# Moving the weighting matmuls ahead of the score matmuls, and interleaving K and V gathers, in the paged decode stage of a hybrid decoder

## The chip, the cores and the metric

The kernel runs on one core of one Trainium2 chip. The metric is the device time of one execution in microseconds: 3216.91 us before the change, the median of 3 runs (3211.47 to 3229.54).

## The reference, cut to what matters

The reference is one inference step of a hybrid decoder, for a prompt of 2048 tokens and for 8 decode entries of 4 new tokens each. The change touches only one part of the decode side: stick-breaking attention over the paged cache (8192 past tokens per entry, 64 pages of 128 keys, 8 heads of 64).

```python
def _stick_breaking(q, k, v, q_pos, k_pos, bias):
    z = jnp.einsum('bqhd,bkhd->bhqk', q, k).astype(jnp.float32) / math.sqrt(HEAD_DIM)
    z = z + bias.astype(jnp.float32)[None, :, None, None]
    mask = (k_pos[None, :] < q_pos[:, None])[None, None]
    log_1m = jnp.where(mask, jax.nn.log_sigmoid(-z), 0.0)
    rest = lax.cumsum(log_1m, axis=3, reverse=True) - log_1m
    a = jnp.where(mask, jnp.exp(jax.nn.log_sigmoid(z) + rest), 0.0)
    return jnp.einsum('bhqk,bkhd->bqhd', a.astype(v.dtype), v)
...
        k_past = cache_k_sb[i][page_table].reshape(dec_b, past, N_HEADS_SB, HEAD_DIM)
        v_past = cache_v_sb[i][page_table].reshape(dec_b, past, N_HEADS_SB, HEAD_DIM)
        k_all = jnp.concatenate([k_past.astype(ka.dtype), ka], axis=1)
        v_all = jnp.concatenate([v_past.astype(va.dtype), va], axis=1)
        o_sb = _stick_breaking(qa, k_all, v_all, pos_s, kpos_s, sb_bias[i])
```

Everything is float32. The K and V caches that this part has to read are 2 x 134 MB.

## The kernel before, in words

`build` runs seven stages one after the other: two projections, stick-breaking and dilated attention of the prompt, `stick_breaking_sample` (the stage of the change), dilated attention of the sample, and the merge. Names of tiles in this stage begin with `sbs_`.

**Blocks.** The stage works in 32 blocks (`N`), 4 for each decode entry (`NSB`), from the newest keys to the oldest. A block is 16 pages, and comes in as 4 gathers of K and 4 of V. A gather brings 128 rows of 2048 float32, 1 MiB, through an indirect DMA that GpSimd issues (line 1500). K and V have a ring of 8 such slots each (`k_ring`, `v_ring`), so two blocks.

**What is done to a block n.** `turn_page` (line 1734): PE transposes each of the 16 pages of K in 4 matmuls, into one of 4 PSUM banks (`sbs_ps_T`). A copy takes each bank to `sbs_kT`: the even pages on ACT (line 1655), the odd ones on DVE (line 1572). `score` (line 1779): 16 matmuls of queries by `sbs_kT` into `sbs_Z`; it waits for all 16 copies. Then the softmax-free weights: `exp` on ACT (1660), `cut` on DVE (1577), `ln` on ACT (1664), `softplus` on DVE (1581), `scan` on DVE (1590), `offset` on PE (1743, 1746), `argument` on DVE (1605), `weights` on ACT (1668), `turn_weights` on PE (1752), `copy_weights` on ACT (1674). `weigh` (line 1767): 16 matmuls of the weights by V into `sbs_O`. At the end of each entry there are a `mask` on DVE, `pick_rows` on PE (1787) and one more matmul for the new tokens (1764).

**Order.** Each engine's order is written out by hand, software-pipelined by one block. Iteration n of PE (lines 1789 to 1810) turns pages 0 to 7 of block n+1, does `offset(n)`, turns pages 8 to 11, does `turn_weights(n)`, turns pages 12 to 15, and ends with `score(n+1)` and then `weigh(n)`. ACT and DVE begin iteration n with `exp(n)` and with the copy of page 1, and put `cut`, `ln`, `softplus` and `scan` between the copies. Page 4 and later wait for a bank to be copied, and the copies of a block wait for the score of the block before.

**Gathers.** GpSimd issues in order. A gather of K waits until the chunk 8 gathers earlier in its ring has been turned (`k_turned`), one of V until the block two earlier has been weighed (`av_done`). In the loop from line 1505 the 4 gathers of K of block n stand before the 4 of V of block n-1.

Of the kernel before, what the change touches and what calls it, by code (L numbers as in the profile page):

```python
# [1388 lines left out]
def stick_breaking_sample(nc, t, held, paged_loaded):  # L1389
# [5 lines left out]
    NC = 4  # L1395
    GP = 4
# [3 lines left out]
    N = DEC_B * NSB  # L1400
    RING = 2 * NC
# [4 lines left out]
    with ctx:  # L1406
# [18 lines left out]
        k_ring = m.sb("k_ring", [P, RING, GP, W])  # L1425
        v_ring = m.sb("v_ring", [P, RING, GP, W])
# [26 lines left out]
        k_loaded = m.sems("k_loaded", RING)  # L1453
        v_loaded = m.sems("v_loaded", RING)
        k_turned = m.sem("k_turned")
# [15 lines left out]
        av_done = m.sem("av_done")  # L1471
# [21 lines left out]
        @block.gpsimd  # L1493
        def _(pool):
            pool.wait_ge(rows_step, 2)

            def gather(q, pages, ring, loaded):
                b, s, j = q // (NC * NSB), q // NC % NSB, q % NC
                at = GROUPS * b + GROUPS - NC * s - (j + 1)
                pool.indirect_dma_start(ring[:, q % RING, :, :].rearrange("p g c -> p (g c)"), None,  # L1500
                                        pages[0].rearrange("n (s g) h d -> (n s) (g h d)", g=GP),
                                        bass.IndirectOffsetOnAxis(ap=rows[:, at:at + 1], axis=0)) \
                    .then_inc(loaded[q % RING], 16)

            for n in range(N + 1):
                if n < N:
                    for q in range(NC * n, NC * n + NC):
                        if q >= RING:
                            pool.wait_ge(k_turned, GP * (q - RING + 1))
                        gather(q, t["cache_k_sb"], k_ring, k_loaded)  # L1510
                if n > 0:
                    if n > 2:
                        pool.wait_ge(av_done, n - 2)
                    for q in range(NC * n - NC, NC * n):
                        gather(q, t["cache_v_sb"], v_ring, v_loaded)

        @block.vector
        def _(dve):
# [189 lines left out]
        def _(pe):  # L1708
# [40 lines left out]
            def turn_weights(n):  # L1749
                pe.wait_ge(a_done, n + 1)  # L1750
                for i in range(GP):
                    tr = nc.tensor.transpose(AT[:, i * P:(i + 1) * P], a[:, :].rearrange("p (n g) -> p g n", g=GP)[:, i, :], ident[:, :])
                tr.then_inc(a_turned, 1)
# [29 lines left out]
            def pick_rows(b):  # L1783
                pe.wait_ge(o_masked, b + 1)
                if b > 0:
                    pe.wait_ge(row_copied, b)
                nc.tensor.matmul(R[0:DEC_S, :], pick[:, :], o_own[:, :], start=True, stop=True).then_inc(picked, 1)

            for n in range(-1, N):
                nxt = n + 1 < N  # L1790
                if nxt:
                    for x in range(8):
                        turn_page(n + 1, x)
                if n >= 0:
                    offset(n)
                if nxt:
                    for x in range(8, 12):
                        turn_page(n + 1, x)
                if n >= 0:
                    turn_weights(n)  # L1800
                if nxt:
                    for x in range(12, 16):
                        turn_page(n + 1, x)
                if n >= NSB and n % NSB == 0:
                    pick_rows(n // NSB - 1)
                if nxt:
                    score(n + 1)
                if n >= 0:
                    weigh(n)
            pick_rows(DEC_B - 1)  # L1810


# [855 lines left out]
```

## Time and profile before

| what | value |
|---|---|
| time, median of 3 runs | 3216.91 us |
| profiled execution: its own time | 3216.91 us |
| its span | 3215.0 us |
| PE busy | 2895.4 us, 90% of the span |
| DVE, ACT, POOL busy | 1647.1, 1463.3, 634.2 us |
| bytes moved by DMA | 574.13 MB, of them 348.22 MB on GpSimd's queue |
| the stage of the change | about 1879 us (first gather) to 2578 us |

The table is from the profile's page, its last line from the timeline. The stage is a fifth of the span. PE, PEld (weight loads), DVE, ACT and POOL (GpSimd) are the engines. Line numbers are those of the kernel before. In a timeline, the part in square brackets says how long the engine had been idle and what released it.

### The profile page before, as it was taken

Reading aid. Unit: us, or ns where it says so; the run is one execution under the profiler, and the core shown is the slowest. Engines: PE = TensorE matmul, PEld = TensorE weight load, DVE = VectorE, ACT = ScalarE, POOL = GpSimd, SP = SyncE. Lnnn points to the kernel's source line nnn. Section 1 sums busy time; section 2 is a strip of 40 time slices with the busy share of each in tenths; the row PEclk is TensorE's granted clock in tenths of the full one; section 3 lists DMA queues with packets and bytes.
Section 4 is the critical chain, followed back from the end, with each engine's and each line's share of the span. In section 5 each row is a group of like instructions: output and inputs, shape, how many; then the busy total and the mean of one; then the engine's idle time right before and its main releaser. Section 6 shows DMA issues by size and latency. Waiting matters only on the chain. (4 is left out here: it accounts for less than half of the span.)

```text
span 3215.0 us, 47096 instructions
## 1 busy us (share of the span) xinstructions
PE 2895.4 (90%) x17542; PEld 2089.5 (65%) x17542; DVE 1647.1 (51%) x2730; ACT 1463.3 (46%) x2578; POOL 634.2 (20%) x908
## 2 busy tenths in 40 slices
PE   7999989999999999998999938888888773799998
PEld 5888858887655555556888835555544441588887
DVE  2000032222787878786666635545555534666663
ACT  4221131111677877775655524545444423333332
POOL 0000001111222222220321253333333200000000
PEclk9999999999899999999999969988999986899999
DMA  6656765555201000104332279999999786433321
GB/s 205 210 201 214 241 200 192 187 196 186 86 8 34 7 27 1 43 4 104 99 81 61 63 272 402 409 400 390 383 409 413 293 330 223 131 104 104 104 84 41
DMA packets 209765, 574.13 MB, mean 179 GB/s; under 512 B 40096, under 2 KB 109184, under 8 KB 173728
## 3 DMA queue, kind: packets, MB, share of 16 engines
q0 software_dynamic: 45568, 348.22, 28.0%
q1 hardware_dynamic: 164000, 223.27, 21.1%
q8 instruction: 125, 2.05, 0.3%
q14 instruction: 72, 0.59, 0.1%
HBM read 494.67 MB, written 143.73 MB: 199 GB/s over the span
## 5 line engine op out<-in xcount | busy, mean ns | idle before, releaser
L1572 DVE COPY sbs_kT<-sbs_ps_T 128x512 f32<-128x512 f32 x256 | 270.6, 1085 | 302.9 <-PE sbs_ps_T L1734 298.1
L495 PE MATMUL proj_ps_G<-proj_w_hi,proj_xT_hi 128*128 128x512 f32 x1024 | 400.6, 391 | 1.6 <-DVE proj_xT_lo L352 1.6
L497 PE MATMUL proj_ps_G<-proj_w_lo,proj_xT_hi 128*128 128x512 f32 x1024 | 399.2, 390 | 0.0
L499 PE MATMUL proj_ps_G<-proj_w_hi,proj_xT_lo 128*128 128x512 f32 x1024 | 399.0, 390 | 0.0
L434 ACT ACTIVATE proj_out<-proj_ps_G,proj_stat 128x512 f32<-128x512 f32 (+1 forms) x136 | 93.4, 688 | 581.2 <-PE proj_ps_G L499 576.5
L1734 PE MATMUL sbs_ps_T<-held,sbs_k_ring 128*128 128x128 f32 x2048 | 279.7, 292 | 44.2 <-ACT sbs_kT L1655 36.6
L1655 ACT ACTIVATE sbs_kT<-sbs_ps_T 128x512 f32<-128x512 f32 x256 | 259.2, 1108 | 115.7 <-PE sbs_ps_T L1734 115.2
L1734 PEld LDWEIGHTS sbs_ps_T<-held,sbs_k_ring 128*128 128x128 f32 x2048 | 249.4, 153 | 87.4 <-issue 51.5
L703 POOL CAST sbp_sp_hi<-sbp_sp 128x512 fp32r<-128x512 f32 (+3 forms) x320 | 171.9, 551 | 484.2 <-DVE sbp_sp L751 484.0
L751 DVE SCALAR_TENSOR_TENSOR sbp_sp<-sbp_Z,sbp_el 128x512 f32<-128x512 f32 (+3 forms) x320 | 180.6, 606 | 116.5 <-ACT sbp_el L833 116.5
L495 PEld LDWEIGHTS proj_ps_G<-proj_w_hi,proj_xT_hi 128*128 128x128 f32 x1024 | 192.7, 188 | 41.3 <-DVE proj_xT_lo L352 1.8
L499 PEld LDWEIGHTS proj_ps_G<-proj_w_hi,proj_xT_lo 128*128 128x128 f32 x1024 | 192.7, 188 | 40.3
L497 PEld LDWEIGHTS proj_ps_G<-proj_w_lo,proj_xT_hi 128*128 128x128 f32 x1024 | 192.7, 188 | 39.5
L828 ACT ACTIVATE sbp_el<-sbp_Z 128x1024 f32<-128x1024 f32 (+3 forms) x160 | 143.9, 900 | 150.9 <-PE sbp_Z L917 149.6
L757 DVE TENSOR_TENSOR sbp_sp_lo<-sbp_sp,sbp_sp_hi 128x512 fp32r<-128x512 f32 (+3 forms) x320 | 192.0, 640 | 0.0
L352 DVE TENSOR_TENSOR proj_xT_lo<-proj_ps_T,proj_xT_hi 128x512 fp32r<-128x512 f32 (+1 forms) x34 | 21.1, 663 | 318.8 <-ACT proj_xT_hi L421 318.8
L1500 POOL DMA_INDIRECT sbs_v_ring<-in_cache_v_sb,sbs_rows x128 | 121.6, 950 | 269.2 <-PE sbs_O L1767 239.2
L1265 ACT ACTIVATE dil_sc<-dil_Z,dil_keep 128x256 f32<-128x256 f32 (+1 forms) x384 | 162.5, 449 | 4.4 <-DVE dil_keep L1196 4.4
L1500 POOL DMA_INDIRECT sbs_k_ring<-in_cache_k_sb,sbs_rows x128 | 131.9, 1030 | 160.3 <-PE sbs_ps_T L1734 135.8
L956 PE MATMUL sbp_L<-sbp_a,sbp_v_all 128*64 128x512 f32 (+3 forms) x640 | 152.4, 554 | 0.9 <-DVE sbp_LE L770 0.9
L1196 DVE TENSOR_REDUCE dil_keep<-dil_Z 128x2 f32<-128x512 f32 (+1 forms) x160 | 103.1, 686 | 88.0 <-PE dil_Z L1327 88.0
L840 ACT ACTIVATE sbp_a<-sbp_Z 128x1024 f32<-128x1024 f32 (+3 forms) x160 | 143.5, 897 | 9.8 <-PE sbp_Z L932 3.7
(295 smaller groups left out, 5819.8 us busy)
## 6 DMA issues: line engine op xcount, KB each, us to landing
out_k_win_s<-in_cache_k_win POOLq DMA_DIRECT2D x16, 2044.0 KB
out_v_win_s<-in_cache_v_win POOLq DMA_DIRECT2D x16, 2044.0 KB
dls_k_in<-in_cache_k_win SPq DMA_DIRECT2D x16, 1024.0 KB, 10.3
dls_v_in<-in_cache_v_win SPq DMA_DIRECT2D x16, 1024.0 KB, 14.4
proj_out<-in_w_in SPq DMA_DIRECT2D x28, 512.0 KB, 5.1
merge_o<-scratch_o_dil SPq DMA_DIRECT2D x48, 256.0 KB, 4.7
proj_x_in<-in_x_prompt SPq DMA_DIRECT2D x16, 512.0 KB, 4.2
scratch_xT_hi<-proj_xT_hi SPq DMA_DIRECT2D x16, 512.0 KB, 4.7
```

What stands on the lines that cost most here:

```text
L495: nc.tensor.matmul(ps_G[0:n, g, :], xT_hi[:, slot, k, 0:n], w_hi[:, k, cols], start=(k == 0), stop=False)
L497: nc.tensor.matmul(ps_G[0:n, g, :], xT_hi[:, slot, k, 0:n], w_lo[:, k, cols], start=False, stop=False)
L499: mm = nc.tensor.matmul(ps_G[0:n, g, :], xT_lo[:, slot, k, 0:n], w_hi[:, k, cols], start=False, stop=(k == KC - 1))
L703: nc.gpsimd.tensor_copy(sp_hi[:, b, h, c:512], sp_[:, b, h, c:512]).then_inc(hi_done, 1)
L751: nc.vector.scalar_tensor_tensor(out=sp_[:, b, h, c:512], in0=Z[:, z(g), h, c:512], scalar=LINEAR, in1=el[:, b, h, c:512], op0=ALU.max, op ...
L757: nc.vector.tensor_tensor(sp_lo[:, b, h, c:512], sp_[:, b, h, c:512], sp_hi[:, b, h, c:512].bitcast(F32), ALU.subtract).then_inc(lo_done, 1)
L956: mm = nc.tensor.matmul(L[h * DH:(h + 1) * DH, c:512], v_all[:, j, p * P + h * DH:p * P + (h + 1) * DH], a[:, g % 2, h, c:512], start=True ...
L1265: e = nc.scalar.activation(sc[:, g % 2, h, cols], Z[:, 2 * (g % 2) + h, cols], ACT.Exp, bias=keep[:, b % 2, 0, x + n, h:h + 1], accum_out= ...
L1500: pool.indirect_dma_start(ring[:, q % RING, :, :].rearrange("p g c -> p (g c)"), None, pages[0].rearrange("n (s g) h d -> (n s) (g h d)", ...
L1572: nc.vector.tensor_copy(by_lane(kT[:, j, :, :])[:, :, i, :], ps_T[:, x % TB, :].rearrange("p (a n) -> p a n", a=PAIRS)).then_inc(kT_odd, 1)
L1655: nc.scalar.activation(by_lane(kT[:, j, :, :])[:, :, i, :], ps_T[:, x % TB, :].rearrange("p (a n) -> p a n", a=PAIRS), ACT.Copy).then_inc( ...
L1734: tr = nc.tensor.transpose(ps_T[:, x % TB, pr * P:(pr + 1) * P], k_ring[:, q % RING, i, pr * P:(pr + 1) * P], ident[:, :])
```

## The change

Two orders change; no work is added or taken away. On PE, `weigh(n)` now stands before `score(n+1)`. On GpSimd, one gather of K and one of V alternate, V one block behind K, and the wait of a V gather is written per gather, with the same threshold as before.

```diff
-            for n in range(N + 1):
-                if n < N:
-                    for q in range(NC * n, NC * n + NC):
-                        if q >= RING:
-                            pool.wait_ge(k_turned, GP * (q - RING + 1))
-                        gather(q, t["cache_k_sb"], k_ring, k_loaded)
-                if n > 0:
-                    if n > 2:
-                        pool.wait_ge(av_done, n - 2)
-                    for q in range(NC * n - NC, NC * n):
-                        gather(q, t["cache_v_sb"], v_ring, v_loaded)
+            for q in range(NC * N + NC):
+                if q < NC * N:
+                    if q >= RING:
+                        pool.wait_ge(k_turned, GP * (q - RING + 1))
+                    gather(q, t["cache_k_sb"], k_ring, k_loaded)
+                if q >= NC:
+                    if q - NC >= RING:
+                        pool.wait_ge(av_done, (q - NC - RING) // NC + 1)
+                    gather(q - NC, t["cache_v_sb"], v_ring, v_loaded)
...
                 if n >= NSB and n % NSB == 0:
                     pick_rows(n // NSB - 1)
+                if n >= 0:
+                    weigh(n)
                 if nxt:
                     score(n + 1)
-                if n >= 0:
-                    weigh(n)
             pick_rows(DEC_B - 1)
```

On PE, an iteration in the middle of an entry reads so before (the last rows are the first page turns of the next iteration):

```order
L1743 MATMUL sbs_AT<-sbs_S,held 128x1
L1746 MATMUL sbs_AT<-sbs_run,held 128x1
L1734 MATMUL sbs_ps_T<-held,sbs_k_ring 128x128 x16
L1752 MATMUL sbs_AT<-held,sbs_a 128x128 x4
L1734 MATMUL sbs_ps_T<-held,sbs_k_ring 128x128 x16
L1779 MATMUL sbs_Z<-sbs_kT,sbs_q_pad 32x512 x16
L1767 MATMUL sbs_O<-sbs_v_ring,sbs_aT 32x512 x16
L1734 MATMUL sbs_ps_T<-held,sbs_k_ring 128x128 x32
```

and so in the changed kernel, whose line numbers are 2 lower there:

```order
L1741 MATMUL sbs_AT<-sbs_S,held 128x1
L1744 MATMUL sbs_AT<-sbs_run,held 128x1
L1732 MATMUL sbs_ps_T<-held,sbs_k_ring 128x128 x16
L1750 MATMUL sbs_AT<-held,sbs_a 128x128 x4
L1732 MATMUL sbs_ps_T<-held,sbs_k_ring 128x128 x16
L1765 MATMUL sbs_O<-sbs_v_ring,sbs_aT 32x512 x16
L1777 MATMUL sbs_Z<-sbs_kT,sbs_q_pad 32x512 x16
L1732 MATMUL sbs_ps_T<-held,sbs_k_ring 128x128 x32
```

The 16 matmuls into `sbs_O` (`weigh`) have moved from behind the 16 into `sbs_Z` (`score`) to between them and the last page turns.

GpSimd's queue at the start of the stage, before:

```order
L44 ISA
L1493 UNCONDITIONAL_BRANCH
L1500 DMA sbs_k_ring<-in_cache_k_sb,sbs_rows 128x2048 x8
L1500 DMA sbs_v_ring<-in_cache_v_sb,sbs_rows 128x2048 x4
L1500 DMA sbs_k_ring<-in_cache_k_sb,sbs_rows 128x2048 x4
```

and in the changed kernel:

```order
L44 ISA
L1493 UNCONDITIONAL_BRANCH
L1500 DMA sbs_k_ring<-in_cache_k_sb,sbs_rows 128x2048 x5
L1500 DMA sbs_v_ring<-in_cache_v_sb,sbs_rows 128x2048
L1500 DMA sbs_k_ring<-in_cache_k_sb,sbs_rows 128x2048
```

The groups of four have become single gathers in turn; three gathers of K in each block now stand behind a gather of V that waits for `weigh`.

## Rows read from the trace of the kernel before

**Rows 1.** The page, its span and the 40 equal slices.
```profile
span 3215.0 us, 47096 instructions
...
PEclk9999999999899999999999969988999986899999
...
GB/s 205 210 201 214 241 200 192 187 196 186 86 8 34 7 27 1 43 4 104 99 81 61 63 272 402 409 400 390 383 409 413 293 330 223 131 104 104 104 84 41
```

**Rows 2.** Busy time by stretch; last three columns are clock, DMA share, GB/s.
```profile
1886.00:1906.00 20.00, 6.54 (x61) 6.06 (x60) 5.34 (x18) 2.86 (x5) 5.72 (x7) 0.59 1.01 420
2063.28:2083.10 19.82, 16.18 (x140) 10.29 (x136) 10.76 (x13) 10.12 (x12) 8.06 (x8) 1.00 1.01 416
2100.00:2200.00 100.00, 85.28 (x646) 55.22 (x638) 51.35 (x66) 47.46 (x55) 38.53 (x38) 0.91 0.96 385
2400.00:2500.00 100.00, 81.25 (x670) 50.13 (x666) 54.67 (x69) 50.35 (x60) 39.78 (x40) 1.00 1.01 413
```

**Rows 3.** Groups by line, 1900 to 2700 us: count | busy us, mean ns | idle before.
```profile
L1779 PE MATMUL sbs_Z<-sbs_kT,sbs_q_pad 128*32 128x512 f32 x1024 | 116.5, 594 | 33.3 <-ACT sbs_kT L1655 31.4 <-DVE sbs_kT L1572 1.3 <-issue 0.6
...
L1734 PE MATMUL sbs_ps_T<-held,sbs_k_ring 128*128 128x128 f32 x2048 | 279.7, 292 | 44.2 <-ACT sbs_kT L1655 36.6 <-issue 6.9 <-DVE sbs_aT_new L1564 0.6
...
L1500 POOL DMA_INDIRECT sbs_k_ring<-in_cache_k_sb,sbs_rows x120 | 124.3, 1036 | 147.4 <-PE sbs_ps_T L1734 135.8 <-issue 11.6
...
L1500 POOL DMA_INDIRECT sbs_v_ring<-in_cache_v_sb,sbs_rows x124 | 117.8, 950 | 268.0 <-PE sbs_O L1767 239.2 <-issue 28.8
```

**Rows 4.** Timeline of PE over one iteration: start, length, instruction, idle before.
```profile
2043.20 3.02 PE L1734 MATMUL sbs_ps_T<-held,sbs_k_ring 128*128 128x128 f32 x24
2047.38 1.09 PE L1734 MATMUL sbs_ps_T<-held,sbs_k_ring 128*128 128x128 f32 x8 [1.16 <-ACT sbs_kT L1655]
2049.34 0.38 PE L1743 MATMUL sbs_AT<-sbs_S,held 128*128 128x1 f32 x2 [0.87 <-DVE sbs_S L1590]
...
2053.09 1.94 PE L1734 MATMUL sbs_ps_T<-held,sbs_k_ring 128*128 128x128 f32 x16 [0.33 <-ACT sbs_kT L1655]
2056.27 3.64 PE L1779 MATMUL sbs_Z<-sbs_kT,sbs_q_pad 128*32 128x512 f32 x32 [1.25 <-ACT sbs_kT L1655]
2059.70 3.64 PE L1767 MATMUL sbs_O<-sbs_v_ring,sbs_aT 128*32 128x512 f32 x32
2063.28 1.97 PE L1734 MATMUL sbs_ps_T<-held,sbs_k_ring 128*128 128x128 f32 x16
```

**Rows 5.** Timeline of PE and ACT around the end of one score, in another iteration.
```profile
2209.30 3.64 PE L1767 MATMUL sbs_O<-sbs_v_ring,sbs_aT 128*32 128x512 f32 x32
...
2209.56 0.69 ACT L1660 ACTIVATE sbs_sp<-sbs_Z,held 128x512 f32<-128x512 f32 x1 [4.15 <-PE sbs_Z L1779]
...
2212.87 3.02 PE L1734 MATMUL sbs_ps_T<-held,sbs_k_ring 128*128 128x128 f32 x24
...
2213.57 1.12 ACT L1655 ACTIVATE sbs_kT<-sbs_ps_T 128x512 f32<-128x512 f32 x1 [3.31 <-PE sbs_ps_T L1734]
...
2215.38 0.63 ACT L1664 ACTIVATE sbs_sp<-sbs_sp 128x512 f32<-128x512 f32 x1 [0.70 <-DVE sbs_sp L1577]
```

**Rows 6.** Timeline of PE near the end of the stage.
```profile
2517.77 3.64 PE L1779 MATMUL sbs_Z<-sbs_kT,sbs_q_pad 128*32 128x512 f32 x32 [0.31 <-ACT sbs_kT L1655]
...
2559.05 3.64 PE L1779 MATMUL sbs_Z<-sbs_kT,sbs_q_pad 128*32 128x512 f32 x32 [1.25 <-ACT sbs_kT L1655]
...
2566.66 0.38 PE L1743 MATMUL sbs_AT<-sbs_S,held 128*128 128x1 f32 x2 [0.53 <-DVE sbs_S L1590]
```

**Rows 7.** Timeline of POOL: the first V gather of three iterations.
```profile
1941.39 0.94 POOL L1500 DMA_INDIRECT sbs_v_ring<-in_cache_v_sb,sbs_rows  x1 [8.52 <-PE sbs_O L1767]
...
2464.48 0.94 POOL L1500 DMA_INDIRECT sbs_v_ring<-in_cache_v_sb,sbs_rows  x1 [7.40 <-PE sbs_O L1767]
...
2546.36 0.94 POOL L1500 DMA_INDIRECT sbs_v_ring<-in_cache_v_sb,sbs_rows  x1 [15.39 <-PE sbs_O L1767]
```

**Rows 8.** All gathers of line 1500: time from issue to landing.
```profile
DMA to landing us min/median/max: 5.9/12.5/15.8
```

## The prediction

> **What bounds the kernel now.** I read the page first. The slices of GB/s show where the stage of the change lies: seven in a row at 383 to 413 GB/s, with a granted clock of PE of 8 or 9 tenths of full speed [rows 1]. So two things are near their limit there, PE and the DMA engines, and the question is which of them sets the pace.
>
> The table by stretch tells how near. At the start of the stage 12 gathers are queued and nothing but the DMA engines can be slow: they move 420 GB/s. In an iteration at full clock (1.00, 2.4 GHz) they move 416, over 100 us at full clock 413, and over 100 us in which the mean clock is 0.91 only 385 [rows 2]. The DMA rate follows PE's clock, so PE sets the pace; but at full clock little is left. A block is 8 gathers of 1 MiB, 8.39 MB: at 420 GB/s that is 19.97 us.
>
> The groups by line then show what PE waits for. Before `score` it is idle 33.3 us in all, nearly all of it for the ACT copy into `sbs_kT`; before the page turns 44.2 us, for ACT too. Neither row names a DMA [rows 3]. GpSimd is the one that waits, for PE (135.8 us at K, 239.2 us at V).
>
> The timeline of one iteration puts this in order [rows 4]. The reader is to see three gaps: 1.16 us before page 6, 0.87 before `offset`, 1.25 before `score`. The iteration runs from 2043.20 to 2063.28, so 20.08 us. The third gap comes because `score(n+1)` needs the copies of pages 14 and 15, which PE has just turned; the 3.58 us of `weigh(n)` that need none of these copies stand behind it.
>
> **PE's new order.** No instruction is added or removed. The page turns end at 2053.09 + 1.94 = 2055.03, `score` starts 1.24 us later. With `weigh` there instead, PE goes on at once if the transposed weights are copied (they are turned ahead of pages 12 to 15) and V has landed. `weigh` takes 3.58 us, more than the 1.24 that the copies still need, so `score` then starts without a wait. That gives 1.25 us for each iteration in which the gap is whole.
>
> The iterations: 31 have both a score and a weigh, and the first score of the stage has no weigh to move. 7 of the 31 close an entry; there `pick_rows` already fills part of the gap and 0.31 us is left [rows 6]. Of the other 24 one is the last. So 23 x 1.25 = 28.8 and 7 x 0.31 = 2.2, together 31.0 us; the group row bounds it from above with 33.3 less the first score's gap.
>
> The last iteration goes the other way. Before, `score(31)` starts at 2559.05 and is done 3.43 us later, and its chain from `exp` to `offset` at 2566.66 runs under `weigh(30)` and 0.53 us of waiting [rows 6]. Now `weigh(30)` comes first and nothing covers the chain. From the page turns' end to `offset` it was 2566.66 - 2557.80 = 8.9 us; it becomes 3.58 + 3.43 + 4.2 (the chain alone, from 2562.48) = 11.2. That costs 2.4 us, once. PE's sum is 31.0 - 2.4 = 28.6 us; its upper bound is the 33.3, its lower one I take up below.
>
> **What is late next: the chain from score.** `exp(n+1)` used to run under `weigh(n)`: ACT had waited idle 3.31 us when page 0 was turned. Now page 0 is turned right behind `score`, and ACT has `exp` to do first. `exp` starts 0.26 us after the instruction that follows `score` and takes 0.69, the copy of page 0 started 0.70 us after the first turn (the next instruction at 2209.30, the turns from 2212.87) [rows 5]. With the turn's slower start the copy moves from +0.70 to about +0.8. Then ACT waits 0.70 us for `cut` on DVE, which stands behind DVE's copy of page 1, as before. So 0.1 us of lateness falls into a wait of 0.70 and costs nothing. If `exp` were later by more than that, each further us would cost 30 us over the stage, since `offset` already waits 0.87 us for this chain.
>
> **GpSimd's new order.** The same 256 gathers, each about 0.95 us and 0.31 between two (28.8 us of issue idle over some 94 gaps) [rows 3]. Let W be the end of `weigh(n-3)`. Before, K of block n was issued as pages were turned in the iteration ahead of W, V of block n-1 right after W. Now K's gathers 1 to 3 stand behind V's first, which waits for W. All but K's first are issued in one burst from W to W + 9. That is a loss of 5 to 10 us of lead for three gathers. Do they still come in time? I take a gather's own latency as 3.4 us beyond its transfer (the fastest lands after 5.9 us [rows 8], of which 2.5 are its 1 MiB) and B for what is still queued at W. K's gather 1 is second: it lands at W + B + 8.7. It is needed for page 4 of the next iteration but one, at W + 3.5 + 18.8 + 2 = W + 24.3. K's gather 3 is sixth, lands at W + B + 18.7 and is needed at W + 32.3. V's last is seventh, lands at W + B + 21.2 and is needed by `weigh` at W + 34.2. The least slack is 13 us minus B. With B near nothing the reorder costs 0.
>
> **Does B grow?** At full clock, four iterations take 2546.36 - 2464.48 = 81.88 us, 20.47 each; the whole steady part, 29 iterations, takes 2546.36 - 1941.39 = 604.97 us, 20.86 each [rows 7]. The difference, 11.4 us, is what the stretches at 1.2 GHz cost. With 31.0 / 30 = 1.03 off, PE asks for a block every 19.83 us, or 19.44 at full clock throughout. Against 19.97 for the DMA, B grows 0.1 to 0.5 us a block, 4 to 15 us over the stage, and the slack is 13. So the DMA engines, full from then on, take 0 to 2 us of the gain, and if they do that, PE has won some of the 11.4 us of low clock. I leave both out. `weigh`'s earlier end releases V's gathers earlier, which only feeds B.
>
> **Sum.** The execution profiled took 3216.91 us (span 3215.0), which is the median of the runs. 3216.9 - 28.6 = 3188.3; I say 3188.
>
> **Rivals.**
>
> *The DMA engines take over* (chance 0.17). For it: full-clock rates of 413 to 416 with a DMA share of 1.01 [rows 2]; maybe 413 is all there is, when gathers are issued in bursts. Then a block takes 20.3 us and 29 blocks 589.1, a gain of 15.9; at 416 it is 584.9 and 20.1; less the 2.4 of the end, 13.5 to 17.7, so 3199 to 3203, in the middle 3201. Against it: the 420 at the start, and the slack of 13 us, which may be used up once.
>
> The Trainium skill has a harder form of this ("DMA: Bandwidth & Descriptors", section "Where 436 GB/s comes from"): for transfers between HBM and SBUF the HBM side binds at about 358 GB/s for a core. By that rule a block could not take less than 23.4 us, and the change would bring nothing. The 413 to 420 GB/s of these stretches deny it here; the page's other ceiling, 435 for the fabric, would be an estimate of 19.3 us a block and leave my sum as it is.
>
> *The gap only moves* (0.11). The 1.25 us could come back before page 6 or `offset`, if the copies by ACT and DVE or the chain were the true limit. Then the time is 3217, within 3 us. Against it: in a full-clock iteration of 19.82 us DVE is busy 10.76 and ACT 10.12 [rows 2], and the two earlier gaps hang on the order from page 0 on, which doesn't change.
>
> *K comes late behind V* (0.07), the side of slower. Place: page 4 or page 12 of an iteration, PE waiting for `k_loaded`, or V's last gather before `weigh`. W, the burst, the landing and the next `weigh` but one form a loop of two iterations, so each us of landing beyond the 13 of slack costs half a us an iteration, 15 us over the stage. The gain is eaten at 2 us beyond, and at 3 the kernel is slower by 0.5%: about 3233. For it: three K gathers lose up to 10 us of lead, and the queue is never empty. Against it: no gather here took over 15.8 us to land [rows 8], and V's last would need over 34.
>
> **How the numbers follow.** 0.5% of 3217 is 16 us, about what a measurement of this kernel can tell from no change. Forecast 0.65, around 3188, its own range 3176 to 3199: the 11.4 us of low clock may shrink or grow with the new rhythm. The DMA rival is half on the side of faster (up to 3201), half within: faster 0.65 + 0.09 = 0.74, same 0.08 + 0.11 = 0.19, slower 0.07. The range reaches into the DMA rival, and down by the low clock: 3174 to 3207.
>
> **What would show it.** Right: the idle before `score` falls from 33.3 us to about 2, an iteration at full clock takes 18.8 us in the timeline and the V gathers of four iterations come 77.8 us apart; at the end of the stage PE waits some 4 us before the last `offset`, and the gaps before page 6 and `offset` are unchanged. GpSimd issues eight gathers in 10 us after each `weigh`, with landings up to some 25 us. Wrong: PE or its weight loads waiting for a DMA at the page turns in many iterations (the DMA or the K rival), a longer gap before page 6 (`exp` in the way), or iterations at 20 us with a rate of 413.

## The result, and the profile after

The changed kernel takes 3326.57 us (median of 4 runs, 3321.88 to 3334.59), the kernel before beside it 3220.3 (4 runs): a ratio of 1.0336, 95% interval 1.0303 to 1.037. It is slower by 106 us, where I had forecast 3188, faster by 29. The time lies far outside the range of 3174 to 3207.

The profiled execution took 3332.23 us. Its page, to be held against [rows 1]:

```profile
span 3330.1 us, 47096 instructions
...
PEclk9999999998999999999999688888888887799999
...
GB/s 198 216 206 201 221 226 189 195 180 198 14 18 28 26 1 35 11 93 82 61 65 86 195 338 344 328 345 354 326 346 344 327 247 253 145 107 116 107 81 40
```

The span is 115.1 us longer. Ahead of the stage and behind it little differs; in the stage the slices read 326 to 354 GB/s instead of 383 to 413, and the clock is 8 tenths throughout. The table by stretch answers to [rows 2] (last columns: clock, DMA share, GB/s):

```profile
2100.00:2200.00 100.00, 74.60 (x547) 48.43 (x547) 46.81 (x58) 43.52 (x50) 29.98 (x32) 0.84 0.85 343
2400.00:2500.00 100.00, 76.75 (x556) 50.43 (x555) 46.63 (x57) 45.39 (x52) 29.97 (x32) 0.84 0.85 343
```

The DMA engines are idle 15% of the time and PE is busy 75 to 77 of 100 us where it was 81 to 85, at a lower clock besides: neither of them sets the pace. Over 1940 to 2500 us the granted clock is 0.84, before 0.95. The groups by line from 1900 to 2700 us answer to [rows 3]:

```profile
L1570 DVE COPY sbs_kT<-sbs_ps_T 128x512 f32<-128x512 f32 x256 | 273.6, 1091 | 403.4 <-PE sbs_ps_T L1732 329.2 <-remote 72.1 <-issue 1.9
...
L1777 PE MATMUL sbs_Z<-sbs_kT,sbs_q_pad 128*32 128x512 f32 x1024 | 117.4, 599 | 3.8 <-DVE sbs_kT L1570 3.8
...
L1500 POOL DMA_INDIRECT sbs_k_ring<-in_cache_k_sb,sbs_rows x120 | 112.5, 937 | 57.0 <-PE sbs_ps_T L1732 27.7 <-issue 26.5 <-remote 2.7
...
L1741 PE MATMUL sbs_AT<-sbs_S,held 128*128 128x1 f32 x64 | 18.4, 356 | 119.0 <-DVE sbs_S L1588 119.0
```

The same groups in the kernel before, of DVE's copies and of `offset`:

```profile
L1572 DVE COPY sbs_kT<-sbs_ps_T 128x512 f32<-128x512 f32 x256 | 270.6, 1085 | 302.9 <-PE sbs_ps_T L1734 298.1 <-issue 4.1
...
L1743 PE MATMUL sbs_AT<-sbs_S,held 128*128 128x1 f32 x64 | 13.6, 282 | 31.7 <-DVE sbs_S L1590 24.8 <-issue 4.1 <-ACT sbs_kT L1655 2.9
```

Three things are to be seen. The idle time before `score` (L1777) has gone from 33.3 to 3.8 us: that part of the forecast came about. `offset` (L1741) now waits 119.0 us for `scan`, where it waited 31.7 us. And the copies by DVE (L1570) have 72.1 us of idle time put down to `remote`, a releaser that the kernel before does not show at this line: the wait ended by an event that the trace cannot tie to the matmul, which had long ended. Besides, PE's page turns are busy for 319.2 us, before for 279.7; the lower clock has its part in that, and how large it is was not separated.

One iteration, all engines, answers to [rows 4] and [rows 5]:

```profile
2083.54 3.64 PE L1765 MATMUL sbs_O<-sbs_v_ring,sbs_aT 128*32 128x512 f32 x32
...
2087.00 3.62 PE L1777 MATMUL sbs_Z<-sbs_kT,sbs_q_pad 128*32 128x512 f32 x32
...
2087.49 0.94 POOL L1500 DMA_INDIRECT sbs_v_ring<-in_cache_v_sb,sbs_rows  x1 [14.72 <-PE sbs_O L1765]
...
2090.55 3.07 PE L1732 MATMUL sbs_ps_T<-held,sbs_k_ring 128*128 128x128 f32 x24
2090.69 0.69 ACT L1658 ACTIVATE sbs_sp<-sbs_Z,held 128x512 f32<-128x512 f32 x1 [6.20 <-PE sbs_Z L1777]
...
2091.27 1.13 ACT L1653 ACTIVATE sbs_kT<-sbs_ps_T 128x512 f32<-128x512 f32 x1
...
2092.66 0.43 DVE L1575 TENSOR_SCALAR sbs_sp<-sbs_sp 128x512 f32<-128x512 f32 x1
...
2095.28 1.05 DVE L1570 COPY sbs_kT<-sbs_ps_T 128x512 f32<-128x512 f32 x1 [2.19 <-remote]
...
2096.18 0.94 POOL L1500 DMA_INDIRECT sbs_k_ring<-in_cache_k_sb,sbs_rows  x1 [0.30 <-issue]
...
2098.09 1.97 ACT L1653 ACTIVATE sbs_kT<-sbs_ps_T 128x512 f32<-128x512 f32 x2 [3.38 <-PE sbs_ps_T L1732]
2098.83 1.05 DVE L1570 COPY sbs_kT<-sbs_ps_T 128x512 f32<-128x512 f32 x1 [1.93 <-remote]
2099.73 1.19 DVE L1588 TENSOR_TENSOR_SCAN sbs_S<-sbs_ones,sbs_sp 128x512 f32<-128x512 f32 x1
...
2100.97 0.59 PE L1741 MATMUL sbs_AT<-sbs_S,held 128*128 128x1 f32 x2 [3.93 <-DVE sbs_S L1588]
```

`weigh`, `score` and the page turns follow each other without a gap. GpSimd's burst of eight gathers begins at 2087.49, beside `score`, and its last row ends at 2097.12. `exp`, the first copy and `cut` come on time, as in [rows 5]. But page 3 was turned by 2093.62 at the latest (the 24 matmuls that hold it end there), and DVE starts its copy at 2095.28. The copies of pages 4 and 5 start at 2098.09 and 2098.83, 1 to 1.7 us after the burst, though PE had turned both pages by 2093.62. So `scan` and with it `offset` are late: from the first page turn to `offset` it takes 10.42 us, where [rows 4] have 6.14. The mean from `offset` to `offset` is 24.28 us over 31 iterations, before 20.68; 31 x 3.6 is 112 of the 115 us.

The updates of PE's own counter of turned pages, read from the semaphore records of the trace, say it directly (us, beginning with the first page; the first page turn starts at 2090.55 and 2212.87):

```
after   2091.22  2091.70  2093.13  2095.25  2098.07  2098.80  2098.86  2098.92
before  2213.54  2213.98  2214.85  2215.47  2215.90  2217.71  2218.14
```

Before (where one record of the eight is missing), a page is signalled every 0.4 to 0.9 us while PE turns, and 1.8 us pass over PE's own wait. After, they come up to 2.8 us apart, and the last three within 0.12 us of each other, when the burst is over. The copies whose engine was waiting start 0.02 to 0.05 us behind these updates, so it is the signal that is late and not the engine that waits for it. The counters of ACT and DVE were on time in the same stretch, and so was PE's signal of `score` (2090.66, its last matmul ends at 2090.62).

### The profile page after: what moved, and what is told of

Read it like the earlier page. It is cut to its first block and busy times, and to the rows that moved or that the text cites. A ratio compares the mean times of both kernels' runs of the same rounds, so it can differ in the third digit from the quotient of the medians.

```text
span 3330.1 us, 47096 instructions
## 1 busy us (share of the span) xinstructions
PE 2939.2 (88%) x17542; PEld 2124.0 (64%) x17542; DVE 1658.2 (50%) x2730; ACT 1477.5 (44%) x2578; POOL 620.7 (19%) x908
## 5 line engine op out<-in xcount | busy, mean ns | idle before, releaser
L1570 DVE COPY sbs_kT<-sbs_ps_T 128x512 f32<-128x512 f32 x256 | 273.6, 1091 | 403.4 <-PE sbs_ps_T L1732 329.2
L1732 PE MATMUL sbs_ps_T<-held,sbs_k_ring 128*128 128x128 f32 x2048 | 319.2, 315 | 62.2 <-ACT sbs_kT L1653 30.1
L1732 PEld LDWEIGHTS sbs_ps_T<-held,sbs_k_ring 128*128 128x128 f32 x2048 | 281.3, 167 | 109.5 <-issue 53.7
L1653 ACT ACTIVATE sbs_kT<-sbs_ps_T 128x512 f32<-128x512 f32 x256 | 271.0, 1102 | 102.3 <-PE sbs_ps_T L1732 84.6
L833 ACT ACTIVATE sbp_el<-sbp_el 128x1024 f32<-128x1024 f32 (+3 forms) x160 | 147.7, 923 | 0.0
```

The lines of the kernel that those rows point to most:

```text
L833: nc.scalar.activation(el[:, g % 2, :, c:512], el[:, g % 2, :, c:512], ACT.Ln, bias=1.0).then_inc(ln_done, 1)
L1570: nc.vector.tensor_copy(by_lane(kT[:, j, :, :])[:, :, i, :], ps_T[:, x % TB, :].rearrange("p (a n) -> p a n", a=PAIRS)).then_inc(kT_odd, 1)
L1653: nc.scalar.activation(by_lane(kT[:, j, :, :])[:, :, i, :], ps_T[:, x % TB, :].rearrange("p (a n) -> p a n", a=PAIRS), ACT.Copy).then_inc( ...
L1732: tr = nc.tensor.transpose(ps_T[:, x % TB, pr * P:(pr + 1) * P], k_ring[:, q % RING, i, pr * P:(pr + 1) * P], ident[:, :])
```

## The experiments

All are compared with runs of the kernel before on the same chip. "Iteration" is the mean from `offset` to `offset` over the 31 of the stage.

### Which half of the change costs

`e1_pe_only` takes PE's new order alone, `e2_gathers_only` GpSimd's new order alone. `e3_v4_k4` has both, but the eight gathers that follow a weighing are four of V and then four of K. `e4_pairs` has PE's new order and moves V two blocks behind K, so that no V gather should wait for a weighing that is still to come and each pair of gathers is released by a turned chunk:

```diff
-            for q in range(NC * N + NC):
+            for q in range(NC * N + 2 * NC):
...
-                if q >= NC:
-                    if q - NC >= RING:
-                        pool.wait_ge(av_done, (q - NC - RING) // NC + 1)
-                    gather(q - NC, t["cache_v_sb"], v_ring, v_loaded)
+                if q >= 2 * NC:
+                    v = q - 2 * NC
+                    if v >= RING:
+                        pool.wait_ge(av_done, (v - RING) // NC + 1)
+                    gather(v, t["cache_v_sb"], v_ring, v_loaded)
```

> Only PE's order is changed (weigh ahead of score); GpSimd's queue is that of the kernel before. Burst theory (eight gathers issued back to back hold up PE's semaphore increments, which is why the copies on DVE and ACT start 2 to 5 us after the page was turned): V's four gathers are now released at the end of weigh and are over before page 3 is turned, so the delay is gone and the forecast of the prediction holds, 3188 to 3200 us. PE-order theory (exp, now behind score, makes the chain late by itself): all of the loss is here, about 3327 us, and the wait before offset is 3.9 us as in the changed kernel. Alternation theory (K and V in turn is what hurts): as the burst theory, 3188 to 3200 us.

> Only GpSimd's order is changed (K and V alternate); PE's order is that of the kernel before. Burst theory: seven gathers stand behind the end of weigh, which now coincides with the first page turns, and run until 10 us into the turns: slower by 80 to 150 us, 3300 to 3370 us, with late copies of pages 3 to 7. PE-order theory: no change, 3217 us within 5. Alternation theory: slower, about 3320 us.

> The changed kernel, but GpSimd issues four gathers of V and then four of K, all eight in one burst behind the end of weigh, with no alternation. Burst theory: as slow as the changed kernel, 3327 us within 10, with DVE's copy of page 3 about 2 us late. Alternation theory: the loss is gone, 3188 to 3200 us. PE-order theory: 3327 us.

> The changed kernel, but V runs two blocks behind K instead of one, so that its wait for weigh is always over when K's wait for a turned chunk is: eight gathers an iteration as before, in four pairs, each released by the turn of four pages. K and V still alternate. Burst theory: no burst is longer than two, so the increments of PE come in time and the gain of the new PE order shows, 3175 to 3195 us. PE-order theory and alternation theory: about 3327 us.

| kernel | us | ratio (95%) | iteration |
|---|---|---|---|
| e1_pe_only | 3240.49 | 1.0077 (1.0051 to 1.0103) | 21.42 |
| e2_gathers_only | 3286.40 | 1.0238 (1.0178 to 1.0298) | 22.96 |
| e3_v4_k4 | 3348.20 | 1.0412 (1.0363 to 1.046) | 24.78 |
| e4_pairs | 3196.71 | 0.9936 (0.9912 to 0.9959) | 20.11 |

The eight gathers cost by their burst, whatever their order (e3, 11 us above what I had put), and alternating does no harm once they come in shorter runs (e4, just above its range). In the trace of e4 an iteration has two pairs and one run of four. *e2*, GpSimd's order alone, is slower by 66 us, less than the 80 to 150 that I had put: its burst begins behind `weigh`, beside the first page turns. Late there are signals of pages (see the count below) and that of `turn_weights`: in 22 of the 32 blocks ACT takes up the turned weights 2.3 us after their last matmul, where in the kernel before it is 0.04 us whenever ACT waits for them. But e1 was a miss for the burst theory as I had put it: no burst of eight, the gap before `score` gone, and still slower than before. Its timeline:

```profile
2471.98 0.94 POOL L1500 DMA_INDIRECT sbs_v_ring<-in_cache_v_sb,sbs_rows  x1 [2.67 <-PE sbs_O L1767]
...
2475.04 1.97 PE L1734 MATMUL sbs_ps_T<-held,sbs_k_ring 128*128 128x128 f32 x16
2475.70 0.93 POOL L1500 DMA_INDIRECT sbs_v_ring<-in_cache_v_sb,sbs_rows  x1 [0.30 <-issue]
...
2476.78 1.06 ACT L1655 ACTIVATE sbs_kT<-sbs_ps_T 128x512 f32<-128x512 f32 x1
2477.67 1.08 DVE L1572 COPY sbs_kT<-sbs_ps_T 128x512 f32<-128x512 f32 x1 [8.28 <-PE sbs_ps_T L1734]
```

The four V gathers now start at the end of `weigh`, so beside `score` and across the first page turn, at 2475.04. The copy of page 0 (ACT, 2476.78) starts 1.74 us after that turn, before 0.70 us [rows 5], because `exp` ahead of it starts at 2476.19, 1.1 us after the last matmul of `score`. Over the stage `exp` starts 1.02 us behind `score` on the mean; in the kernel before it is 0.09 and in the changed kernel 0.07 us. The copy of page 1 starts 1.04 us after the burst's last row ends. So a burst of four can do it too; this led to the next four kernels.

### Pairs, pauses, bytes, place

`e5_pairs_oldpe` is e4 with `score` ahead of `weigh` again. `e6_spaced` is the changed kernel with one more instruction behind each gather:

```diff
                     .then_inc(loaded[q % RING], 16)
+                k = len(issued)
+                issued.append(q)
+                if k > 0:
+                    pool.wait_ge(spaced, k)
+                nc.gpsimd.memset(spare[:, :], 0.0).then_inc(spaced, 1)
```

`e7_tiny` is e4 with four more gathers of 8 KB, not used for anything, behind the first pair of each block:

```diff
                     gather(v, t["cache_v_sb"], v_ring, v_loaded)
+                    if v % NC == 0 and q < NC * N:
+                        if v > 0:
+                            pool.wait_ge(tiny, 16 * v)
+                        for i in range(4):
+                            pool.indirect_dma_start(spare[:, i, :], None,
+                                                    t["cache_k_sb"][0].rearrange("n s h (x d) -> (n s h x) d", d=16),
+                                                    bass.IndirectOffsetOnAxis(ap=rows[:, 0:1], axis=0)).then_inc(tiny, 16)
```

`e8_v_after_score` is e1 with one line more:

```diff
                         pool.wait_ge(av_done, n - 2)
+                        pool.wait_ge(scored, n - 1)
```

> The gathers in pairs of the third experiment's fast version (V two blocks behind K, each pair released by a turned chunk), but PE in its old order, with the score ahead of the weighing. It separates the two gains that the fast version mixes. Theory A (the pairs only take the bursts away, and PE's new order is what saves 1.25 us an iteration): the idle before the score is back at about 30 us and the time is 3205 to 3220, the kernel before within 0.5%. Theory B (PE's order is worth nothing, the fast version won by its pacing of the transfers alone): 3190 to 3202, the same as the fast version's 3197. The floor by the DMA engines, some 20.0 us a block at 420 GB/s, allows both.

> The changed kernel with a fill of 128x512 in GpSimd's own memory work (0.52 us in the trace of the kernel before) behind each gather, so that the eight gathers behind a weighing start some 1.9 us apart instead of 1.24 and the burst takes 15 us instead of 9. Number of gathers outstanding at its end: about 2 instead of 4. Burst theory in its form 'GpSimd's back-to-back issue holds PE's signals up': each signal then gets through in the next pause; iteration 20 to 22 us instead of 24.3, time 3195 to 3260, and DVE's and ACT's waits that are put down to remote (88 us together) fall below 20. In its form 'what is in flight holds them up': the same within a little, since less is in flight. Rival (the order of K and V in the ring is what costs: V's first gather waits for a weighing and K stands behind it): nothing changes for the better, 3330 or more.

> The fast version in pairs, with four more gathers of 128 rows of 64 bytes behind the first pair of each block: 8 KB each, so nothing for the DMA engines to carry, but four more issues by GpSimd, back to back with the pair ahead of them and the pair behind. It tells the issue from the bytes. If it is GpSimd's issue of descriptors without a pause that holds PE's signals up: the copies of pages 2 to 8 come 2 to 5 us late again, waits put down to remote are back, iteration 22 to 25 us, time 3250 to 3340. If it is the bytes in flight: 3190 to 3210, as the fast version, perhaps 5 us more. If tiny packets cost the DMA engines their rate: the GB/s of the stage fall while PE waits for k_ring or v_ring at a DMA, not for copies.

> PE in its new order, the gathers in the order of the kernel before (four K, then four V), but the four V gathers wait until the score that follows the weighing is done as well, so their burst of 4.7 us begins 3.6 us later, behind the score instead of beside it, where it began in the kernel before. The same kernel without this wait took 3240. Phase theory (a burst that spans the score's end holds up the signal of the score and of the first pages turned; one that starts behind it does no harm, as before): idle before pages and offset is as in the kernel before, the gap before the score stays gone, 3188 to 3205. If every burst of four costs the same wherever it lies, or PE's new order itself costs time: 3235 to 3250 as without the wait. If V then lands too late for the weighing: PE waits for DMA into v_ring, over 3240.

| kernel | us | ratio (95%) | iteration |
|---|---|---|---|
| e5_pairs_oldpe | 3215.01 | 0.9994 (0.9974 to 1.0015) | 20.85 |
| e6_spaced | 3184.36 | 0.9908 (0.9879 to 0.9937) | 19.63 |
| e7_tiny | 3271.88 | 1.0176 (1.0128 to 1.0223) | 22.54 |
| e8_v_after_score | 3183.15 | 0.9892 (0.9858 to 0.9927) | 19.71 |

*e5*: the pairs alone are worth nothing, so e4's gain is PE's order. *e6*: a fill behind each gather takes 142 us off the changed kernel, and brings it 1% below the kernel before, better than I had expected. With the pauses the order of K and V in the queue costs nothing. *e7*: gathers that carry next to nothing bring the delay back (columns: start, length, instruction, idle before):

```profile
2085.03 0.94 POOL L1503 DMA_INDIRECT sbs_v_ring<-in_cache_v_sb,sbs_rows  x1 [0.30 <-issue]
...
2086.27 0.95 POOL L1522 DMA_INDIRECT sbs_spare<-in_cache_k_sb,sbs_rows  x1 [0.30 <-issue]
...
2091.29 0.94 POOL L1503 DMA_INDIRECT sbs_k_ring<-in_cache_k_sb,sbs_rows  x1 [0.30 <-issue]
...
2095.03 0.60 ACT L1683 ACTIVATE sbs_aT<-sbs_AT 128x512 f32<-128x512 f32 x1 [3.13 <-remote]
...
2097.90 1.08 DVE L1581 COPY sbs_kT<-sbs_ps_T 128x512 f32<-128x512 f32 x1 [4.64 <-remote]
```

Ten gathers go out in a row (the last of them at 2095.03 too), and DVE, which has nothing else to do, gets its page at 2097.90 after 4.64 us, put down to `remote` again. ACT takes up the turned weights at 2095.03, and PE had ended them at 2090.78. The rival that I had named, small packets that slow the DMA engines, would make PE wait for gathers, and no wait of PE is put down to one in this stage; the rate is 371 to 377 GB/s in two stretches of 100 us, so fewer bytes moved in a microsecond than in e4. So four more issues with next to no bytes bring the delay back: it is the issue by GpSimd and not the bytes. The 8 KB gather keeps GpSimd busy for 0.95 us, the 1 MiB gather for 0.94. The Trainium skill ("Perfetto Trace Analysis", section "DMA Instruction — SWDGE (GPSIMD)") reads such a row in this way: it is the time in which GpSimd's cores write the descriptors, not the transport. The two lengths agree with it.

*e8* is my forecast of PE's order come true. PE over one iteration:

```profile
1972.03 0.38 PE L1744 MATMUL sbs_AT<-sbs_S,held 128*128 128x1 f32 x2 [0.89 <-DVE sbs_S L1591]
...
1977.68 3.64 PE L1768 MATMUL sbs_O<-sbs_v_ring,sbs_aT 128*32 128x512 f32 x32
1981.14 3.62 PE L1780 MATMUL sbs_Z<-sbs_kT,sbs_q_pad 128*32 128x512 f32 x32
1984.69 3.04 PE L1735 MATMUL sbs_ps_T<-held,sbs_k_ring 128*128 128x128 f32 x24
...
1990.82 0.38 PE L1744 MATMUL sbs_AT<-sbs_S,held 128*128 128x1 f32 x2 [0.88 <-DVE sbs_S L1591]
```

From `offset` to `offset` 18.79 us, with no gap between pages, `weigh` and `score`. And the DMA engines in e8:

```profile
2100.00:2200.00 100.00, 86.95 (x702) 53.04 (x698) 55.68 (x70) 51.70 (x61) 38.62 (x40) 0.97 1.01 420
```

That is 420 GB/s at a share of 1.01, as in the first row of [rows 2], and e4 reads the same two figures there. The engines that I had as a rival are now nearly full, yet in e8 no wait of PE is put down to a gather; in e4 there are 12 before `weigh`, 11.8 us together.

The start of the stage is a case that the trace of the kernel before had shown already. There GpSimd issues 12 gathers in a row, from 1878.82 to 1893.55:

```profile
1889.72 0.27 PE L1718 MATMUL sbs_ps_T<-sbs_kT_new,sbs_q_pad 128*32 128x32 f32 x3 [0.52 <-issue]
...
1892.62 0.93 POOL L1500 DMA_INDIRECT sbs_v_ring<-in_cache_v_sb,sbs_rows  x1 [0.30 <-issue]
1895.57 0.47 DVE L1544 TENSOR_SCALAR sbs_zn<-sbs_ps_T,held 32x256 f32<-32x256 f32 x1 [11.40 <-DMA proj_rope<-in_rope]
```

PE's last small product starts at 1889.72 and is done 0.27 us later; DVE, which waits for that product, takes it up at 1895.57, 5.6 us late (the releaser in brackets is a DMA of a stage long done). The same two instructions in e6:

```profile
1882.73 3.62 PE L1725 MATMUL sbs_ps_T<-sbs_kT_new,sbs_q_pad 128*32 128x32 f32 x64 [12.85 <-DVE sbs_q_pad L1547]
...
1886.39 0.47 DVE L1551 TENSOR_SCALAR sbs_zn<-sbs_ps_T,held 32x256 f32<-32x256 f32 x1 [3.72 <-PE sbs_ps_T L1725]
```

DVE starts 0.04 us after PE's last product. From first gather to first `offset` it is 40.27 us instead of 46.76.

### How long a pause, and is it the pause

`e9_score_spaced` is e8 with e6's fill, `e10_before_spaced` the kernel before with it. `e11_fills_apart` is the changed kernel with eight fills a block in a place where GpSimd waits anyway:

```diff
                 if q >= NC:
+                    if q % NC == 0:
+                        for i in range(2 * NC):
+                            fill()
                     if q - NC >= RING:
```

`e12_short_pause` and `e14_half_pause` are e6 with a smaller fill (`spare` of 16 or 256 columns instead of 512). `e13_burst_after_score` is the changed kernel, without fills, with e8's additional wait before the V gathers.

> The version that did best so far (PE's new order, four K then four V, V's burst held back until the score is done: 3183, iteration 19.7) with the fill of 128x512 behind each gather, as the candidate to beat both kernels. If pauses between gathers do for bursts whatever their place: the start of the stage, where twelve gathers go out in a row, is some 6 us shorter (first gather to first offset 40.3 instead of 45.7 us, as in the spaced version), the iteration stays at 19.6 to 19.7 since PE bounds it, and the time is 3174 to 3182. If the fill costs something of its own on GpSimd or beside it: 3185 to 3200.

> The kernel before with nothing but the fill of 128x512 behind each gather. It says what the pauses are worth where no burst falls on a signal that counts except at the start of the stage. Theory (only the start's twelve gathers cost, 5.6 us between PE's last small product and VectorE's start on it): first gather to first offset 40 us instead of 46.8, iteration as before at 20.7, time 3208 to 3213, within 0.5% of the kernel before. Rival (pauses are worth much in every iteration, and the gain of the spaced version comes from them rather than from PE's order): 3185 to 3200, iteration under 20.2.

> The changed kernel with the same fills, eight a block, but all of them ahead of the wait for the weighing, where GpSimd waits anyway, and none between the gathers: the same work on GpSimd, the same burst of eight back to back. If the pause between two gathers is what lets PE's signals through: nothing gained, 3315 to 3340, iteration 24, waits put down to remote back. If the fills helped in some other way (later gathers, other memory traffic): 3184 to 3260, as the spaced version.

> The changed kernel with a fill of 128x16 (0.11 us in the trace of the kernel before) behind each gather instead of 128x512 (0.54): two gathers start some 1.25 to 1.35 us apart instead of 1.65. It asks how long a pause must be. If any other instruction between two gathers is enough: 3180 to 3200, iteration 19.6 to 20. If the pause has to be long enough for the work of one gather to drain: between, 3220 to 3320, with the signals still late in part of the iterations. If it has no effect at all: 3325 or more.

> The changed kernel (both orders new) with one more wait: the first V gather of a burst also waits for the score behind the weighing, so the burst of eight begins some 0.9 us after the first page turn instead of 3 us before it, without any pause between the gathers. If the place of the burst's start decides (it must not lie beside the score): 3183 to 3200, like the version with four V gathers held back in the same way. If its length does (nine microseconds without a pause, against 4.7 to 7 in the versions that did well): the pages from 2 on are late again, and since the burst ends 4 us later than in the changed kernel, 3340 to 3420. Between (some iterations one, some the other): 3230 to 3320.

> The changed kernel with a fill of 128x256 behind each gather: the starts of two gathers some 1.4 us apart, between the 1.25 that helped nothing (3331) and the 1.65 that gave all (3184). If the delay of PE's signals is a backlog that builds up in proportion to how much faster the gathers come than they are served: about half of the loss gone, 3230 to 3290. If any real idle time between two gathers lets the signals through: 3184 to 3200. If the gathers must come slower than some rate between 1.4 and 1.65: 3310 to 3335.

| kernel | us | ratio (95%) | iteration |
|---|---|---|---|
| e9_score_spaced | 3187.62 | 0.9908 (0.9883 to 0.9934) | 20.06 |
| e10_before_spaced | 3219.65 | 1.0014 (0.9995 to 1.0032) | 20.96 |
| e11_fills_apart | 3323.42 | 1.0324 (1.0287 to 1.0361) | 24.25 |
| e12_short_pause | 3330.76 | 1.035 (1.0315 to 1.0385) | 24.27 |
| e13_burst_after_score | 3228.12 | 1.0034 (1.0016 to 1.0052) | 21.05 |
| e14_half_pause | 3195.05 | 0.9931 (0.9908 to 0.9955) | 20.10 |

*e11*: the same fills, away from the gathers, gain nothing. DVE's copies wait as in the changed kernel:

```profile
L1584 DVE COPY sbs_kT<-sbs_ps_T 128x512 f32<-128x512 f32 x256 | 274.3, 1097 | 401.1 <-PE sbs_ps_T L1746 323.3 <-remote 74.2 <-issue 3.5
```

*The pause's length.* Two gathers with the fill between them, of e12, e14 and e6:

```profile
2083.12 0.95 POOL L1503 DMA_INDIRECT sbs_k_ring<-in_cache_k_sb,sbs_rows  x1 [0.18 <-issue]
...
2084.07 0.13 POOL L1514 MEMSET sbs_spare<- 128x16 f32 x1
2084.38 0.95 POOL L1503 DMA_INDIRECT sbs_v_ring<-in_cache_v_sb,sbs_rows  x1 [0.18 <-issue]
```

```profile
2096.81 0.94 POOL L1503 DMA_INDIRECT sbs_v_ring<-in_cache_v_sb,sbs_rows  x1 [9.04 <-PE sbs_O L1777]
...
2097.76 0.33 POOL L1514 MEMSET sbs_spare<- 128x256 f32 x1
...
2098.24 0.94 POOL L1503 DMA_INDIRECT sbs_k_ring<-in_cache_k_sb,sbs_rows  x1 [0.16 <-issue]
```

```profile
2082.72 0.95 POOL L1503 DMA_INDIRECT sbs_k_ring<-in_cache_k_sb,sbs_rows  x1 [0.16 <-issue]
...
2083.66 0.54 POOL L1511 MEMSET sbs_spare<- 128x512 f32 x1
...
2084.37 0.95 POOL L1503 DMA_INDIRECT sbs_v_ring<-in_cache_v_sb,sbs_rows  x1 [0.16 <-issue]
```

In e12 the fill lies in time that was idle anyway: the gathers start 1.26 us apart, against 1.24 in the changed kernel, and nothing is gained. At 1.43 us (e14) the time is 3195, at 1.65 (e6) 3184. So for these bursts the turn lies between 1.26 and 1.43 us, and it is steep: the delay is not in proportion to the pause.

*e13*: moving the burst of eight behind `score` gets back most of the loss, but not all; 3228 is just under the 3230 to 3320 that I had put for the mixed case. The waits of DVE's copies for `remote` fall to 3.5 us in all between 1935 and 2520 us. Its burst in one iteration:

```profile
2112.04 0.94 POOL L1500 DMA_INDIRECT sbs_v_ring<-in_cache_v_sb,sbs_rows  x1 [11.01 <-PE sbs_Z L1778]
...
2113.28 1.18 POOL L1500 DMA_INDIRECT sbs_k_ring<-in_cache_k_sb,sbs_rows  x1 [0.30 <-issue]
...
2120.01 0.75 PE L1751 MATMUL sbs_AT<-held,sbs_a 128*128 128x128 f32 x4 [0.27 <-ACT sbs_a L1667]
...
2120.97 0.94 POOL L1500 DMA_INDIRECT sbs_k_ring<-in_cache_k_sb,sbs_rows  x1 [0.30 <-issue]
...
2123.51 0.60 ACT L1673 ACTIVATE sbs_aT<-sbs_AT 128x512 f32<-128x512 f32 x1 [0.40 <-remote]
```

It runs from 2112.04 to 2121.91. The signals of the first pages get through, those at its end don't: `turn_weights` ends at 2120.76, and ACT takes it up at 2123.51, 2.75 us late. Over the stage this signal is taken up 2.2 us late on the mean in 29 of the 32 blocks; in the changed kernel and in e8 it is 0.04 us whenever ACT waits. So the place of a burst decides which signals are late and what that costs. Where signals get through, single gathers take longer: 1.18 us at 2113.28, where the changed kernel's bursts read 0.93 or 0.94 throughout and its K gathers average 937 ns against 1036 before [rows 3]. It looks as if either the signals or the gathers give way; that reading was not tested.

*A count over the whole stage.* Of the copies into `sbs_kT` before which ACT or DVE sat idle, this many start over 0.5 us after the last matmul of their page (the ends of matmuls are modelled):

| kernel | late, of those waited for | longest, us |
|---|---|---|
| before | 7 of 144 | 1.8 |
| changed | 123 of 286 | 5.3 |
| e2 | 61 of 147 | 3.8 |
| e12, pause too short | 127 of 281 | 5.4 |
| e14 | 21 of 126 | 1.5 |
| e6 | 0 of 91 | 0.1 |
| e13 | 55 of 114 | 3.8 |
| e7 | 113 of 165 | 6.5 |
| e8 | 19 of 120 | 1.9 |

The kernel before and e8 also issue four to six gathers in a row at that pace or little slower, behind `weigh` or `score`, and few signals are late there. So in these two kernels a short run in that place is close to harmless.

*e9 and e10* gain nothing. Both shorten the start as expected (39.7 us from first gather to first `offset`), and both lose it again: from 1940 to 2500 us the granted clock is 0.94 in e9, 0.95 in e8, and 0.93 in e10, 0.95 in the kernel before. In e10 the 31 iterations take 8.6 us more than before, and the start gave 7.1. For e10 that is a miss; for e9 the time lies in the range of the second alternative, that the fill costs something of its own, and whether it is the fill or the clock was not separated. That this always goes together I can't say from one profile each.

## Why the prediction was wrong, step by step

*PE's new order, +31.0 us.* Right. In e8 the first 30 iterations take 594.3 us, before 626.5: 32.3 less. The iteration at full clock was forecast at 18.8 us and is 18.79, four iterations at 77.8 and they are 77.81 (`offset` at 1953.25 and at 2031.06).

*The last iteration, -2.4 us.* Right (its own terms, 11.2 less 8.9, give 2.3): in e8 from the last `offset` but one to the last it takes 16.69 us, before 14.55, so 2.1 lost. `offset` waits 3.98 us, forecast was about 4.

*The chain from `score`, 0.* Right as to its cause: in the changed kernel `exp` starts at 2090.69, the first copy at 2091.27, 0.72 us behind the first turn. What made `offset` late was not `exp`.

*GpSimd's new order, 0.* This step failed. I worked out when a gather lands and when its data is needed, and that part holds: median 13.0 and at most 17.3 us to landing, before 12.5 and 15.8 [rows 8], where I had put up to some 25, with no wait of PE for a gather. I even wrote down "one burst from W to W + 9", and then asked only what the burst carries and not what its issue does to the engines beside it. That term was 0. Between the changed kernel and e8, whose PE order is the same, it is 24.28 - 19.71 = 4.57 us for each of 31 iterations, 141.8 us; the medians of the two differ by 143. By e1, which has PE's new order and the old queue, 88.9 us of it are GpSimd's order (24.28 against 21.42), and 52.9 us are V's four gathers, released earlier by PE's order (21.42 against 19.71). The lower granted clock that came with the waits is inside these sums.

The step failed because two other rows weren't read. The start of the stage showed 12 gathers in a row and, under them, a signal 5.6 us late. And PE's order moved `weigh` 3.6 us forward, which releases V's gathers beside `score` instead of behind it; I had noted that this "only feeds B". That is the 52.9 us, and it makes e1 slower than before.

*The DMA engines and B.* The rate went to 420 GB/s when PE asked for it (e4, e6, e8), and PE's waits for gathers stay at nothing in e8. The low clock took its share: e8's mean iteration is 19.71 where 18.8 is the full-clock one; part of that are the ends of entries, 20.7 us and more each.

*The rivals.* The DMA engines did not take over; the gap before `score` did not just move, though one came at `offset`, by another cause. The rival on the side of slower had GpSimd's queue right and the mechanism wrong: it had PE waiting for K, and PE waited for copies of pages that lay ready. My list of what would show it named "a longer gap before page 6 (`exp` in the way)". In the iteration shown that gap is 1.15 us, as before; new are one of 0.97 us before page 7, for DVE's late copy of page 3, and the long one before `offset`. So neither the place nor the reason was right.

Settled by e3, e6, e7, e11, e12 and e14: bursts of eight to twelve gathers that GpSimd issues 1.24 us apart hold up PE's signals, whatever they carry, and in the bursts of eight a start-to-start distance of 1.43 us or more nearly undoes it. In e1 a burst of four, beside the end of `score`, does it too. Left open: how the gathers hold the signals up at all, why the signals of ACT and DVE came on time, and why the signal of `score` is 1 us late in e1 and on time in the changed kernel, though both bursts begin 3.1 us ahead of the end of `score`.

e8 and e6 are both faster than both kernels, e8 with one wait and no fill: 3183.15, 1.1% below the kernel before. The two can't be told apart.

## What to carry to other kernels

Read a burst of gathers or other descriptor-writing DMAs on GpSimd as work that can disturb its neighbours, and look in the trace for what else ends late under one: a consumer idle for `remote`, or a signal up to microseconds behind its matmul. When a reorder moves a wait that heads a queue of such DMAs, write down when the burst then runs and which short signals it covers, and not just whether its data comes in time. A late signal costs time only where an engine waits for it. The repair is cheap: release each gather by its own event, hold the burst back to a stretch in which PE's signals aren't waited for, or put work of 0.33 us (e14) to 0.54 us (e6) between two gathers; 0.13 us (e12) fell into time that was idle anyway and did nothing.

## What the runs showed of the hardware that I had not expected

PE's counters of finished work reached other engines up to 5.6 us late under the 12 gathers at the start of the stage (6.5 us in e7), and three of them arrived within 0.12 us once the burst was over. A gather of 8 KB costs GpSimd 0.95 us, about the 0.94 of one of 1 MiB, and four of them in a burst bring the late signals back. The DMA engines sustain 420 GB/s over whole stretches of 100 us into this kernel's rings, the rate that I had seen only in the first 20 us. And a gain at the start of the stage can be lost again in it: the kernel with `offset` 7 us sooner after the first gather (e10) had a granted clock lower by 0.02 there in its one profile, and ended where it had been.
